# Stick-breaking attention of the prompt: units of up to 1024 keys over two neighbouring PSUM banks, in place of 512 keys in one bank

**Trace summary.** The page is one execution under the profiler, slowest core; times in us unless marked ns, Lnnn a source line. Parts: engine busy times, 40 slices in busy tenths (PEclk is TensorE's granted clock), DMA queues, the critical chain, the costliest instruction groups (busy, mean ns, idle before and its releaser), DMA issues. The chain is left out here.

```text
span 3041.1 us, 56357 instructions
## 1 busy us (share of the span) xinstructions
PE 2888.2 (95%) x21173; PEld 2489.2 (82%) x21173; DVE 1568.4 (52%) x2410; ACT 1200.0 (39%) x2965; POOL 772.8 (25%) x1153
## 2 busy tenths in 40 slices
PE   8999999999999988999899999999996999987999
PEld 6787899988888877755699999998985888876866
DVE  5562134158888964321355555552116777765252
ACT  6421111169999953332321121121225666653000
POOL 2330000046666632122000000000005666641020
PEclk9999999999999999999999999999997999998999
DMA  4443111361440247789721222222234656545243
GB/s 145 130 142 118 45 36 49 99 173 67 104 102 5 67 154 246 247 301 335 228 65 63 63 81 67 63 77 74 71 96 111 149 151 186 140 109 163 87 123 116
DMA packets 402537, 368.80 MB, mean 121 GB/s; under 512 B 83060, under 2 KB 326721, under 8 KB 397141
## 3 DMA queue, kind: packets, MB, share of 16 engines
q1 hardware_dynamic: 387737, 331.67, 37.0%
q0 software_dynamic: 10240, 33.56, 3.3%
q10 hardware_dynamic: 4320, 0.37, 0.1%
HBM read 250.86 MB, written 114.84 MB: 120 GB/s over the span
## 5 line engine op out<-in xcount | busy, mean ns | idle before, releaser
L1993 PE MATMUL D_ps_y<-D_x_hi,D_w_hi 128*128 128x416 f32 x1280 | 454.3, 355 | 5.6 <-PEq L130 3.5
L1995 PE MATMUL D_ps_y<-D_x_hi,D_w_lo 128*128 128x416 f32 x1280 | 452.2, 353 | 0.0
L1994 PE MATMUL D_ps_y<-D_x_lo,D_w_hi 128*128 128x416 f32 x1280 | 448.6, 350 | 0.0
L1103 DVE TENSOR_TENSOR_SCAN B_left<-B_ps_z,B_left,B_one 128x512 f32<-128x512 f32 (+3 forms) x272 | 289.8, 1110 | 81.6 <-ACT B_ps_z L1068 79.2
L1153 POOL TENSOR_TENSOR B_a<-B_take,B_left 128x512 f32<-128x512 f32 (+3 forms) x272 | 255.8, 958 | 125.3 <-PE B_ps_a L1022 82.9
L1993 PEld LDWEIGHTS D_ps_y<-D_x_hi,D_w_hi 128*128 128x128 f32 x1280 | 241.6, 189 | 7.9 <-issue 3.8
L1995 PEld LDWEIGHTS D_ps_y<-D_x_hi,D_w_lo 128*128 128x128 f32 x1280 | 241.2, 188 | 3.4
L1994 PEld LDWEIGHTS D_ps_y<-D_x_lo,D_w_hi 128*128 128x128 f32 x1280 | 241.0, 188 | 2.8
L1066 ACT ACTIVATE B_take<-B_ps_z,B_bias 128x512 f32<-128x512 f32 (+3 forms) x320 | 208.1, 651 | 27.0 <-PE B_ps_z L1012 19.1
L1068 ACT ACTIVATE B_ps_z<-B_ps_z,B_bias 128x512 f32<-128x512 f32 (+3 forms) x320 | 200.4, 626 | 0.0
L2197 DVE SCALAR_TENSOR_TENSOR D_out<-D_ext,D_tap,D_out 128x2048 f32<-128x2048 f32 x72 | 169.3, 2352 | 2.5
(11 more groups left out here) (487 smaller groups left out, 6722.1 us busy)
## 6 DMA issues: line engine op xcount, KB each, us to landing
scratch_strips<-D_out SPq DMA_DIRECT2D x32, 1040.0 KB, 4.8
scratch_turned<-A_turned SPq DMA_DIRECT2D x64, 256.0 KB, 3.0
D_w_raw<-in_w_in_odd SPq DMA_DIRECT2D x32, 512.0 KB, 6.0
B_qk<-scratch_turned SPq DMA_DIRECT2D x23, 384.0 KB, 9.9
scratch_mixT<-A_gate SPq DMA_DIRECT2D x8, 1040.0 KB, 3.9
D_x_lo<-scratch_xT SPq DMA_DIRECT2D x5, 1664.0 KB, 11.2
A_x<-in_x_prompt SPq DMA_DIRECT2D x16, 512.0 KB, 4.1
C_pg_held<-in_cache_k SPq DMA_DIRECT2D x32, 256.0 KB, 3.6
```

What stands on the lines that cost most here:

```text
L1103: dve.tensor_tensor_scan(buf[:, hh, at:at + w][:, ::-1], p_z[n % Z][:, 0:w][:, ::-1], one[:, 0:1].to_broadcast([P, w]), buf[:, hh, at + w: ...
L1993: pe.matmul(dst, w_hi[:, slot, k, :], x_hi[n][:, k, :], start=(k == 0), stop=False)
L1994: pe.matmul(dst, w_hi[:, slot, k, :], x_lo[n][:, k, :], start=False, stop=False)
L1995: mm = pe.matmul(dst, w_lo[slot][:, k, :], x_hi[n][:, k, :], start=False, stop=(k == KC - 1))
```

**Timings so far.**

| what | value |
|---|---|
| time, median of 3 runs (lowest to highest) | 3046.53 us (3041.86 to 3049.42) |
| the profiled execution: its time, its span | 3042.75 us, 3041.1 us |
| TensorE, ScalarE, VectorE busy over the whole span | 2888.2, 1200.0, 1568.4 us |
| instructions of TensorE (matmuls and transposes) over the whole span | 21173 |
| the attention stage | about 630 to 1085 us from the span's start |
| score matmuls in the stage (without 128 for the mask) | 928 |
| `take`, `keep`, scan and GpSimd products in the stage | 320 each |

**Reference program.**

```python
z = jnp.einsum('bqhd,bkhd->bhqk', q, k) / math.sqrt(SB_HEAD_DIM) + bias[None, :, None, None]
mask = k_pos[None, :] < q_pos[:, None]
log_keep = jnp.where(mask, jax.nn.log_sigmoid(-z), 0.0)
suffix = lax.cumsum(log_keep, axis=3, reverse=True) - log_keep
a = jnp.where(mask, jnp.exp(jax.nn.log_sigmoid(z) + suffix), 0.0)
return jnp.einsum('bhqk,bkhd->bqhd', a, v)
```

**Patch.**

- A unit is now up to 1024 keys, aligned to multiples of 1024 from the first key, newest unit first: 192 units in place of 320. A unit of more than 512 keys has its scores in two neighbouring banks of PSUM; the same four banks make two such buffers. `take`, `keep` and the scan are one instruction each over a whole unit.
- Scores, GpSimd products, transposes, copies of the turned weights and products with v go by pieces of up to 512 keys, aligned to the 512-key chunks: 320 pieces, a unit's newer piece first. A score piece is two matmuls: 640 in place of 928.
- TensorE's order is by unit n: the first score piece of n, the turn of the first piece of n-3, the second score piece of n, on odd n the product with v of the pair n-5 and n-4, and then the turn of the second piece of n-3.
- VectorE copies the last piece of each unit of the first head (96 of 320 pieces) and ScalarE the others. VectorE's copy of a piece of n-3 stands ahead of the scan of n; ScalarE's copy of the first piece stands ahead of `take` of n and that of the second behind `keep` of n.
- `left_odd` becomes a part of `left`; rings become 3 `take` buffers of 1024 keys, 4 of `a` and 6 of `aT`.

```diff
--- before.py
+++ after.py
...
-        KB = 4
-        CW_ = KB * P
+        KB, UB = 4, 8
+        CW_, UW = KB * P, UB * P
         PAIRS, CHUNKS, CRING = H0 // 2, NT // KB, 6
-        Z, A, LT, LA = 4, 4, 3, 4
+        A, AT, TAKES, LT = 4, 6, 3, 3
...
-        left_odd = sb("left_odd", [P, 2, 2 * CW_ + 1])
-        aT = sb("aT", [P, A, KB, P])
+        aT = sb("aT", [P, AT, KB, P])
+        take = [sb("take0", [P, UW])]
         skip(early.V + KB * W0 * 4)
-        take = sb("take", [P, A, CW_])
+        take += [sb(f"take{i}", [P, UW]) for i in (1, 2)]
...
-        p_z = [ps(f"z{i}") for i in range(Z)]
+        p_z = [ps(f"z{i}", (P, UW)) for i in range(2)]
...
-        END = NT * P
+        END, ODD_END = NT * P, UB * P
...
-        units = [(pr, t, j, hh) for pr in range(PAIRS) for t in range(NT) for j in range(t // KB + 1) for hh in range(2)]
+        units = [(pr, t, j, hh) for pr in range(PAIRS) for t in range(NT) for j in reversed(range(t // UB + 1)) for hh in range(2)]
...
+        def keys(n):
+            t, j = units[n][1:3]
+            return UB * j, min(UB * (j + 1), t + 1)
+
+        def diagonal(n):
+            return units[n][2] == units[n][1] // UB
+
+        pieces, pieces_of = [], []
+        for n in range(N):
+            lo, hi = keys(n)
+            parts = [(n, at, min(at + KB, hi)) for at in range(lo, hi, KB)][::-1]
+            pieces_of.append(range(len(pieces), len(pieces) + len(parts)))
+            pieces += parts
+
...
+        for n in range(N):
+            wide = len(pieces_of[n]) == 2
+            z = min((0, 2), key=lambda b: max(used_at[b], used_at[b + 1])) if wide else min(range(4), key=lambda b: used_at[b])
+            buffer_of.append(z)
+            scored_after.append([])
+            for p in pieces_of[n]:
+                bank = z + (1 if wide and p == pieces_of[n][0] else 0)
+                scored_after[n].append(bank_user.get(bank))
+                bank_user[bank], used_at[bank] = p, n
+
...
-        def by_dve(n):
-            return n % 2 == 0 and n // 2 % 3 < 2
...
+        def by_dve(p):
+            n = pieces[p][0]
+            return units[n][3] == 0 and p == pieces_of[n][-1]
...
+        def aT_free(eng, p):
+            if p >= AT:
+                eng.wait_ge(s_av, pieces[p - AT][0] // 2 + 1)
...
-            def score(n):
+            def score(n, i):
...
-                if n >= Z:
-                    pe.wait_ge(s_scan, n - Z + 1)
-                lo, hi = keys(t, j)
-                out = p_z[n % Z]
+                if scored_after[n][i] is not None:
+                    pe.wait_ge(s_scan, scans_to(scored_after[n][i]))
+                z, at = at_of(n)
+                at += (lo - keys(n)[0]) * P
+                out = p_z[z]
                 q = qk((pr * CHUNKS + t // KB) % CRING, hh)[:, 0, t % KB * P:(t % KB + 1) * P]
+                on_mask = diagonal(n) and i == 0
...
                 for part in (1, 2):
-                    at = lo
-                    while at < hi:
-                        c = at // KB
-                        to = min(hi, (c + 1) * KB)
-                        mm = pe.matmul(out[:, (at - lo) * P:(to - lo) * P], q,
-                                       qk((pr * CHUNKS + c) % CRING, hh)[:, part, (at - c * KB) * P:(to - c * KB) * P],
-                                       start=(part == 1 and at == lo), stop=(part == 2 and j > 0 and to == hi))
-                        at = to
-                if j == 0:
-                    mm = pe.matmul(out[:, (hi - lo - 1) * P:(hi - lo) * P], ident_b[:, :], mask[:, :], start=False, stop=True)
-                mm.then_inc(s_z, 1)
-
-            def turn(n):
-                pr, t, j, hh = units[n]
-                lo, hi = keys(t, j)
-                pe.wait_ge(s_a, n + 1)
-                if n >= 2:
-                    turned_out(pe, n - 2)
+                    mm = pe.matmul(out[:, at:at + (hi - lo) * P], q,
+                                   qk((pr * CHUNKS + lo // KB) % CRING, hh)[:, part, 0:(hi - lo) * P],
+                                   start=(part == 1), stop=(part == 2 and not on_mask))
+                if on_mask:
+                    mm = pe.matmul(out[:, at + (hi - lo - 1) * P:at + (hi - lo) * P], ident_b[:, :], mask[:, :],
+                                   start=False, stop=True)
+                if p == pieces_of[n][-1]:
+                    mm.then_inc(s_z, 1)
...
-            for m in range(N // 2 + LA):
-                for hh in range(2):
-                    if m < N // 2:
-                        score(2 * m + hh)
-                for hh in range(2):
-                    if LT <= m < N // 2 + LT:
-                        turn(2 * (m - LT) + hh)
-                if m >= LA:
-                    times_v(m - LA)
+            for n in range(N + LT + 3):
+                if n < N:
+                    score(n, 0)
+                if 0 <= n - LT < N:
+                    turn(pieces_of[n - LT][0])
+                if n < N and len(pieces_of[n]) == 2:
+                    score(n, 1)
+                if n % 2 and 0 <= n - LT - 2 < N:
+                    times_v((n - LT - 2) // 2)
+                if 0 <= n - LT < N and len(pieces_of[n - LT]) == 2:
+                    turn(pieces_of[n - LT][1])
...
                 h, w = 2 * pr + hh, (hi - lo) * P
+                z, at = at_of(n)
                 act.wait_ge(s_z, n + 1)
-                if n >= A:
-                    act.wait_ge(s_a, n - A + 1)
-                act.activation(take[:, n % A, 0:w], p_z[n % Z][:, 0:w], ACT.Sigmoid, scale=HD ** -0.5,
+                if n >= TAKES:
+                    act.wait_ge(s_a, pieces_of[n - TAKES][-1] + 1)
+                act.activation(take[n % TAKES][:, 0:w], p_z[z][:, at:at + w], ACT.Sigmoid, scale=HD ** -0.5,
                                bias=bias[:, 0, h:h + 1]).then_inc(s_take, 1)
-                act.activation(p_z[n % Z][:, 0:w], p_z[n % Z][:, 0:w], ACT.Sigmoid, scale=-(HD ** -0.5),
+                act.activation(p_z[z][:, at:at + w], p_z[z][:, at:at + w], ACT.Sigmoid, scale=-(HD ** -0.5),
                                bias=bias[:, 1, h:h + 1]).then_inc(s_keep, 1)
 
-            def turned(n):
-                pr, t, j, hh = units[n]
-                lo, hi = keys(t, j)
...
-            for m in range(N // 2 + LT):
-                for hh in range(2):
-                    if m < N // 2:
-                        weights(2 * m + hh)
-                for hh in range(2):
-                    if m >= LT and not by_dve(2 * (m - LT) + hh):
-                        turned(2 * (m - LT) + hh)
+            for n in range(N + LT):
+                old = [p for p in pieces_of[n - LT] if not by_dve(p)] if n >= LT else []
+                for p in old[:1]:
+                    turned(p)
+                if n < N:
+                    weights(n)
+                for p in old[1:]:
+                    turned(p)
...
-                dve.tensor_tensor_scan(buf[:, hh, at:at + w][:, ::-1], p_z[n % Z][:, 0:w][:, ::-1],
-                                       one[:, 0:1].to_broadcast([P, w]), buf[:, hh, at + w:at + w + 1],
+                dve.tensor_tensor_scan(left[:, hh, at:at + w][:, ::-1], p_z[z][:, z_at:z_at + w][:, ::-1],
+                                       one[:, 0:1].to_broadcast([P, w]), left[:, hh, at + w:at + w + 1],
                                        ALU.mult, ALU.bypass).then_inc(s_scan, 1)
...
-            for m in range(N // 2 + LA + 1):
-                for hh in range(2):
-                    if LT <= m < N // 2 + LT and by_dve(2 * (m - LT) + hh):
-                        turned(2 * (m - LT) + hh)
-                for hh in range(2):
-                    if m < N // 2:
-                        scan(2 * m + hh)
-                if m > LA:
-                    out(m - LA - 1)
+            for n in range(N + LT + 4):
+                for p in pieces_of[n - LT] if LT <= n < N + LT else []:
+                    if by_dve(p):
+                        turned(p)
+                if n < N:
+                    scan(n)
```

More of the change, by code:

```diff
@@ new lines, in end_of, with left_at, at_of @@
+        def end_of(t):
+            return ODD_END if t < UB and t % 2 else END
+        def left_at(n, k):
+            t = units[n][1]
+            return end_of(t) - (t + 1 - k) * P
+        def at_of(n):
+            return buffer_of[n] // 2, buffer_of[n] % 2 * CW_
+        buffer_of, bank_user, scored_after, used_at = [], {}, [], [-4, -3, -2, -1]
+        for n in range(N):
[7 more added lines that the diff above has]
+                bank_user[bank], used_at[bank] = p, n
@@ new lines, in scans_to, with last_reader, end_readers @@
+        def scans_to(p):
+            return pieces[p][0] + 1
+        def last_reader(n, lo, hi):
+            pr, t, j, hh = units[n]
+            a0, a1 = left_at(n, lo), left_at(n, hi)
+            found = None
+            for p in range(pieces_of[n][0]):
+                m, klo, khi = pieces[p]
```

(86 more changed lines are left out.)

61 lines of the change are left out of this document (22 added, 39 removed).

**Estimate beforehand.** TensorE was taken to bound attention before, a chain through the two wide buffers after: 41 us lost, less TensorE's 15 us and a little in narrow units, leaves about 21 us more, 3068 us; range 3025 to 3092 us.

**Outcome.** Slower: a run takes 1.8% more time than it did.

The changed kernel takes 3098.53 us (median of 4 runs, 3096.72 to 3105.04) against 3045.06 us before: ratio 1.0178, 95% interval [1.0158, 1.0199], 53 us slower. The prediction was 3068 us, slower, with a range up to 3092 us.

The account below looks back on a forecast made before the run.

Parts of the forecast that it names:

- That TensorE sets the pace before: Attention stage before the change: TensorE sets the pace, busy 452.64 of 460 us, with ScalarE close behind at 428.37.
- perhaps 15 us: TensorE in the attention stage: its own work shrinks by this much as 288 score matmuls go and its other instructions stay.
- from which the 15 us and a little in the narrow units come back: Attention stage: TensorE's saved 15 us and a little in narrow units reduce the 41 us loss, leaving about 21 us.
- a chain through the two wide buffers: Odd wide units: product with v, turn, copy, scan, next scores take 7.3 us per full pair; TensorE alone needs 6.2 to 6.4.
- The wide units' loss: Attention stage: 32 full wide pairs lose about 0.9 us each, 32 partly filled ones about 0.4, together 41 us.
- The chain's named link: Odd units: scan waits for VectorE's copy, copy for the older unit's last turn, turn for the whole 2.1 us product with v.
- The rival: ScalarE is the real limit: a third of its 256 dropped instructions' fixed parts saves 28 us, about 3018 us; faster 0.26.

**Why the prediction was right in direction and wrong in size.**

**The main cause.** After the change TensorE waits for scans. The same four banks of PSUM are now two buffers of 1024 keys, and a buffer is free for new scores only when its scores have gone through take, keep and a scan, each over the whole unit. Between the first and the last block of the stage TensorE was idle for 4.9 us before and for 71.5 us after. In the 420 us in the middle of the stage it was idle for 60.9 us after the change, and for 50.2 of these its scores waited for a scan. With the change itself, where only the scan was split into pieces of 512 keys that each free their bank, that wait fell to 29.1 us and the kernel took 3077.72 us instead of 3098.53. With units of 512 keys in four banks and a lag of six units between a unit's scores and its turn (ScalarE's copies behind take and keep, and VectorE's share of them one in three, both as before; aligned pieces, their order and the rings for `left`, `a` and `aT` kept from the change) it took 3034.73 us, and TensorE was idle for 4.6 of the 420 us. So the 21 us of the release by whole scans are shown by themselves, and the rest of the 53 us only for the wide units together with the schedule made for them.

The Trainium skill's page "Perfetto Trace Analysis" says in its section "Optimizing Scalar/DVE Operations" that larger operations can help where such an engine is saturated, and that breaking instructions up may help where it is not but causes bubbles on others. The trace agrees with the second for the scan: after the change VectorE was busy 315.93 of 420 us, scores waited for its scans, and splitting them again gave back 21 us.

**That TensorE sets the pace before, right.** With 288 score matmuls fewer and narrow units the kernel took 10 us less than before, against "perhaps 15 us" by the rows.

**The step that failed: "from which the 15 us and a little in the narrow units come back".** The prediction first let a chain through the two wide buffers set the pace of the blocks 4 to 15, 41 us slower, and then took off some 20 us for what TensorE no longer has to do. But all of the 288 dropped score matmuls lie in the blocks 4 to 15: in the blocks 0 to 3 a unit needs two in both kernels. An engine that has just been said to wait can't give back what its dropped instructions took. The trace shows just that: over the same work TensorE's busy time fell by 14.2 us (435.90 to 421.70), as forecast, and its idle time grew by 66.5 us; the difference is the 52 us. The narrow blocks 0 to 3 gave nothing back either; they took 8.8 us more, some 2 us (an estimate) without the work of other blocks that is counted there. Without the credit the prediction's own sum is 3046.5 + 41 = 3088 us.

**The wide units' loss, too small by a fifth.** The prediction gave 0.9 us to each pair of full wide units and 0.4 us to each partly filled one, 41 us; by blocks that is 6.4 us for the blocks 4 to 7, 14.4 for 8 to 11 and 20.8 for 12 to 15. Told by when the first scores of each block start, these blocks lost 3.2, 19.2 and 21.2 us, 43.5 in all. Some turns and products with v are counted in another quarter that way; with them put where they belong, at the rates of the trace before, the losses are about 10, 14 and 26 us, 50 in all, an estimate. So the full pairs came out as priced where narrow units stand beside them (14 against 14.4 us), though there by another loop, through GpSimd's products and a turn, which is luck; the rest was priced too low.

**The chain's named link, not enough.** It put the scan behind a copy, the copy behind a turn and that behind the whole product with v. The trace has this: a scan that starts at 1105.96 us, behind the copy, when its keep had ended at 1105.22. But with TensorE's turn put ahead of the product with v the kernel took 3101.91 us, not less. VectorE then waited longer for keep (180.1 us over the stage, against 142.9). So there are several ways round one buffer of about the same length, and that the price of the named one came near the loss is in part luck. In one block of 14 blocks of keys, 6.35 us lie from the start of an odd unit's full scan (1099.61) to that of the next odd unit's (1105.96, 768 keys), and 6.42 us from there to the next full one's (1112.38): 12.8 us. Before, this block took 10.8 to 11.3 us.

**The rival, wrong.** That ScalarE is the limit and its dropped instructions come back as time: its busy time in the 420 us fell from 393.54 to 328.18 us, and the kernel got slower. With take and keep as 256 more instructions again, the time moved by -3 us or +9 us, depending on the scan.

**What stays open.** What the 32 us that remain with the scan by pieces are made of. The scores' wait for scans is still the largest part of TensorE's idle time there (29.1 of 39.7 us in the 420 us), although take and keep by pieces besides took only 3 us off. Moving scores ahead of turns, and ScalarE's copies behind take and keep, cost 13 us, with the scan whole (3111.37 us) and, with the take buffers also given out by halves, with the scan by pieces (3090.93 against 3077.72). The lag of three units is not priced: with narrow units it cost 94 us (3128.53 against 3034.73 us), but 64.0 of TensorE's 70.4 idle us there were products with v that waited for ScalarE's copies, which is 1.2 us in the change. A longer lag with wide units, with the take buffers that it needs, wasn't tried, nor was VectorE's share of the copies by itself.

**What to carry to other kernels.**

Before instructions are merged over neighbouring buffers, price the loop through one buffer (fill, use, release) against the time per unit of the busiest engine. If the loop is longer, instructions saved on that engine come back as waiting and not as time, so they may not be taken off the forecast; and a release by pieces can be worth more than one instruction less. When blocks are compared by marks in one engine's program, count what else that engine does between the marks. And when an experiment turns one number, such as a lag, look in the trace at which wait it lengthened before its price is carried to another kernel.

**What the runs showed of the hardware.**

A scan's time grows by 2.09 us per 1000 columns: 1.274 us for 512 columns, 2.346 for 1024 over two banks, so merging two saves 0.2 us of duration. Two scans of different heads one behind the other took 2.46 us, and two halves of one head, where the second starts from the first one's last value, 2.60 us. The timeline's rows, first before (two heads), then with the scan by pieces (two halves):

```profile
912.02 2.46 DVE L1103 TENSOR_TENSOR_SCAN B_left<-B_ps_z,B_left,B_one 128x512 f32<-128x512 f32 x2
```

```profile
1076.70 2.60 DVE L1157 TENSOR_TENSOR_SCAN B_left<-B_ps_z,B_left,B_one 128x512 f32<-128x512 f32 x2 [1.12 <-ACT B_ps_z L1113]
```

The Trainium skill's page "DVE: opcode table, instruction layouts, handler registers and perf-mode slots" says in its section "Datapath and trigger behaviour" that the built-in scan runs at half throughput. The trace agrees: VectorE's copies of 512 and of 128 columns in the timeline after take 0.69 and 0.27 us, 1.1 ns per column, against the scan's 2.09.

A take of 1024 columns over two banks lasts 1.119 us, one of 512 lasts 0.710 us; from the start of take to that of keep it is 1.00 us and 0.57 us, so that merging two saved about 0.14 us of ScalarE's time each (2 x 0.57 - 1.00).
